# The row factor of the feed-forward norm moved to the gate and up evictions, and the first weight blocks after both residual norms used unsplit

**Trace summary.** One profiled execution on the slowest core, in us unless ns is written; L12 is line 12 of the kernel. 1 busy time (PEld: TensorE's weight loads), 2 busy tenths in 40 slices (PEclk: granted clock), 3 DMA queues, 4 the chain that ended last, 5 costly groups with the idle time before them and its releaser, 6 DMA issues.

```text
span 540.7 us, 8866 instructions; the slowest of 8 cores (531.9 to 540.7 us)
## 1 busy us (share of the span) xinstructions
PE 502.5 (93%) x3504; PEld 452.5 (84%) x3504; DVE 299.9 (55%) x531; ACT 258.2 (48%) x513; POOL 65.4 (12%) x89
## 2 busy tenths in 40 slices
PE   1989898999999898998998699999999999999787
PEld 1767786886887787886997499999999999999687
DVE  1275427351753602867974866666666663443784
ACT  2355654764646433122756565444455444444561
POOL 0000000040041503481100100000000000101300
PEclk9989898999999998999999699999999999999899
DMA  7898454353322443242273045555555555555331
GB/s 201 278 303 290 161 188 162 105 206 105 130 79 79 122 133 98 78 154 82 85 239 125 32 152 167 188 191 169 186 188 170 190 187 170 187 184 169 116 109 52
DMA packets 28730, 83.96 MB, mean 155 GB/s; under 512 B 4112, under 2 KB 7024, under 8 KB 28688
## 3 DMA queue, kind: packets, MB, share of 16 engines
q1 hardware_dynamic: 28688, 83.39, 46.8%
HBM read 82.02 MB, written 1.47 MB: 154 GB/s over the span
## 4 chain that ended last, share of the span: by engine, by line
PE 83%; DVE 6%; ACT 4%; DMA 4%; issue 1%; SPq 1%; POOL 0%; DVEq 0%; ACTq 0%
PE ps L1739 54%; PE ps L1816 8%; PE ps L1787 7%; DMA xk_raw<-in_x_tok 3%; PE ps L1799 2%; PE ps L1795 1%; PE ps L1756 1%; DMA w_raw<-in_w 1%; PE ps L1710 1%; DVE mix L1372 1%; PE ps L1802 1%; PE ps L1839 1%; ACT wh L967 1%; PE ps L1934 1%; PE ps L1762 1%
## 5 line engine op out<-in xcount | busy, mean ns | idle before, releaser
L1739 PE MATMUL ps<-xh,wh 128*128 128x264 f32 (+1 forms) x624 | 184.0, 295 | 9.0 <-DVE xl L1381 8.5
L1319 DVE TENSOR_TENSOR wl<-w_raw,wh 128x1024 fp32r<-128x1024 f32 x106 | 132.3, 1250 | 87.4 <-ACT wh L967 87.0
L1739 PE MATMUL ps<-xl,wh 128*128 128x264 f32 (+1 forms) x624 | 180.5, 289 | 0.0
L1739 PE MATMUL ps<-xh,wl 128*128 128x264 f32 (+1 forms) x624 | 180.3, 289 | 0.0
L1739 PEld LDWEIGHTS ps<-xh,wh 128*128 128x128 f32 x624 | 120.3, 193 | 11.3 <-issue 9.0
L967 ACT ACTIVATE wh<-w_raw 128x1024 fp32r<-128x1024 f32 x106 | 111.2, 1051 | 31.0 <-PE ps L1739 23.9
L1739 PEld LDWEIGHTS ps<-xl,wh 128*128 128x128 f32 x624 | 120.4, 193 | 0.4
L1739 PEld LDWEIGHTS ps<-xh,wl 128*128 128x128 f32 x624 | 119.8, 192 | 0.0
L1787 PE MATMUL ps<-klw,xt_raw 128*128 128x272 f32 x224 | 58.0, 415 | 11.0 <-DMA xt_raw<-in_x_ch 10.9
L1787 PEld LDWEIGHTS ps<-klw,xt_raw 128*128 128x128 f32 x224 | 44.2, 202 | 22.5 <-issue 12.8
L1816 PE MATMUL ps<-kt,xk 128*128 128x256 f32 x224 | 52.9, 391 | 1.6 <-DVE ptl L1420 1.6
(11 more groups left out here) (227 smaller groups left out, 578.8 us busy)
## 6 DMA issues: line engine op xcount, KB each, us to landing
w_raw<-in_w SPq DMA_DIRECT2D x106, 512.0 KB, 3.6
xk_raw<-in_x_tok SPq DMA_DIRECT2D x14, 512.0 KB, 4.8
xk<-in_x_tok SPq DMA_DIRECT2D x28, 256.0 KB, 2.9
xt_raw<-in_x_ch SPq DMA_DIRECT2D x13, 512.0 KB, 3.8
x<-in_x SPq DMA_DIRECT2D x2, 784.0 KB, 12.0
kl_raw<-in_w_kl SPq DMA_DIRECT2D x2, 544.0 KB, 8.5
out_y<-x SPq DMA_DIRECT2D x8, 132.0 KB, 1.7
xt_raw<-in_x_ch SPq DMA_DIRECT2D x2, 256.0 KB, 9.2
```

The lines of the kernel that those rows point to most:

```text
L1319: V.tensor_tensor(wl[s][:], w_raw[s], wh[n % LARGE][:].bitcast(f32), ALU.subtract).then_inc(w_lo, 1)
L1739: mm = MM(out, w[a][:, at * P:at * P + P], o[b], start=(first and x_ == 0), stop=(last and x_ == 2), skip_group_check=True)
```

**Starting point.**

- median of 3 runs: 541.17 us (540.72 to 541.73)
- profiled execution: its own time / span of its slowest core: 542.5 us / 540.7 us
- TensorE products busy: 502.5 us, 93% of the span
- VectorE busy: 299.9 us, 55%
- ScalarE busy: 258.2 us, 48%
- GpSimd busy: 65.4 us, 12%
- chain that ended last: TensorE 83%, VectorE 6%, ScalarE 4%, DMA 4%
- granted TensorE clock, 8 cores: 0.975 to 0.993

**Task.**

```python
def rmsnorm(x, w):
    y = x * rsqrt(mean(x * x, axis=-1) + EPS)
    return y * w
...
mix = concatenate([o_g, o_s]) @ w_out              # 1024 x 1024
h = x + rmsnorm(mix, w_post_mix)                   # norm "M"
f = rmsnorm(h, w_pre_ffn)                          # norm "F"
f = (silu(f @ w_gate) * (f @ w_up)) @ w_down       # 1024 x 2816 twice, 2816 x 1024
h = h + rmsnorm(f, w_post_ffn)                     # norm "P"
h = h + sigmoid(h @ w_ple_gate) * (p @ w_ple_proj) # 1024 x 1024
```

**Patch.** The weight column of norm F is multiplied into `x` by ScalarE (`scale`) as soon as the residual is added, and the row factor `rs` is multiplied in by VectorE when a gate or an up leaves PSUM. The first four gate and up units and the first two `ple` units are read by TensorE as they were loaded (plain float32, one product a block instead of three). Norm F's mean products come after the third of these units. In norm M VectorE adds up six of the eight squares ahead of one mean product; the residual additions, half of them GpSimd's before, are all VectorE's.

```diff
+    if _f == 0:
+        for _h in range(2):
+            for _kind in ("g", "u"):
+                DIRECT.add(len(UNITS))
+                stream(_kind, _kind, [(_m, k) for k in range(HB * _h, HB * _h + HB) for _m in (0, 1)])
...
+DIRECT |= {len(UNITS), len(UNITS) + 1}
 stream("ple", "ple", [(_m, k) for k in range(KM) for _m in (0, 1)])
...
-    if n + LEAD < NU and ahead:
+    if n + LEAD < NU and ahead and n + LEAD not in DIRECT:
         add("split", n + LEAD)
...
         for m in finished(n - 1):
             add("sq", "M", m)
+            add("sum", "M", m)
...
             add("add", "M", k - 1)
+            add("scale", k - 1)
             add("sq", "F", k - 1)
-            add("mean", "F", k - 1)
+    slot(N_PROJ)
+    slot(N_PROJ + 1)
+    add("load", N_PROJ + 2 + RING - 1)
+    add("split", N_PROJ + 2 + LEAD)
+    add("unit", N_PROJ + 2)
+    for k in range(KM):
+        add("mean", "F", k)
     add("root", "F")
-    apply_and_split("F", unit=N_OUT + LEAD)
-    for n in range(N_PROJ, N_GU):
+    add("evict", N_PROJ + 2)
+    for k in range(KM):
+        add("sp", "F", k)
+    for n in range(N_PROJ + 3, N_GU):
         slot(n)
...
-    apply_and_split("P", True, unit=N_DN + LEAD)
+    for k in range(KM + 1):
+        if k < KM:
+            add("apply", "P", k)
+        if k:
+            add("add", "P", k - 1)
+    for k in range(KM):
+        add("sp", "P", k)
...
         # ScalarE, eviction
                     elif u.kind == "g":
                         table(TANHS)
-                        act.wait_ge(unit_done, n + 1)
-                        if g.m >= 2:
-                            act.wait_ge(*evicted(GROUPS[("g", g.m - 2)]))
-                        A_(ta[g.m % 2][:], out, ACT.Tanh, scale=0.5).then_inc(a_tanh, 1)
+                        act.wait_ge(*evicted(g))
+                        wait(act, v_gf2, g.m - 1)
+                        A_(tb[g.m % 2][:], ta[g.m % 2][:], ACT.Tanh, scale=0.5).then_inc(a_tanh, 1)
                     elif u.kind == "u":
-                        act.wait_ge(*evicted(g))
-                        A_(gh[:, g.m, :], tb[g.m % 2][:], ACT.Copy, scale=0.5).then_inc(a_gh, 1)
+                        act.wait_ge(v_gf2, g.m + 1)
+                        A_(gh[:, g.m, :], ta[g.m % 2][:], ACT.Copy).then_inc(a_gh, 1)
...
+                elif what == "scale":
+                    act.wait_ge(*added("M", a[0]))
+                    A_(mix[:, a[0], :], x[:, a[0], OWN], ACT.Copy, scale=cols[:, W_FFN + a[0]:W_FFN + a[0] + 1]
+                       ).then_inc(a_hw, 1)
...
         # VectorE, eviction
                     elif u.kind == "g":
-                        dve.wait_ge(a_tanh, m + 1)
+                        dve.wait_ge(unit_done, n + 1)
                         wait(dve, v_gl, m - 1)
...
-                        V.scalar_tensor_tensor(tb[m % 2][:], ta[m % 2][:], 1.0, out, ALU.add, ALU.mult
+                        V.scalar_tensor_tensor(ta[m % 2][:], out, -0.5, rs[:, 0:N], ALU.mult, ALU.mult
                                                ).then_inc(ev[g.bank], 1)
                     elif u.kind == "u":
+                        dve.wait_ge(a_tanh, m + 1)
+                        V.scalar_tensor_tensor(tb[m % 2][:], tb[m % 2][:], 1.0, ta[m % 2][:], ALU.add, ALU.mult
+                                               ).then_inc(v_s2, 1)
                         dve.wait_ge(unit_done, n + 1)
-                        dve.wait_ge(*evicted(GROUPS[("g", m)]))
+                        dve.wait_ge(v_s2, m + 1)
                         V.tensor_tensor(tb[m % 2][:], tb[m % 2][:], out, ALU.mult).then_inc(ev[g.bank], 1)
+                        dve.wait_ge(*evicted(g))
+                        V.scalar_tensor_tensor(ta[m % 2][:], tb[m % 2][:], -0.25, rs[:, 0:N], ALU.mult, ALU.mult
+                                               ).then_inc(v_gf2, 1)
                         dve.wait_ge(a_gh, m + 1)
-                        V.scalar_tensor_tensor(gl[:, m, :], tb[m % 2][:], 0.5, gh[:, m, :].bitcast(f32), ALU.mult,
-                                               ALU.subtract).then_inc(v_gl, 1)
+                        V.tensor_tensor(gl[:, m, :], ta[m % 2][:], gh[:, m, :].bitcast(f32), ALU.subtract
+                                        ).then_inc(v_gl, 1)
...
         # TensorE, unit
+                    if n in DIRECT:
+                        if u.kind == "ple":
+                            pe.wait_ge(*added("P", k))
+                        else:
+                            pe.wait_ge(a_hw, k + 1)
+                        mm = MM(ps[:, g.bank, 0:N], w_raw[n % RING][:, at * P:at * P + P],
+                                x[:, k, OWN] if u.kind == "ple" else mix[:, k, :], start=first, stop=last,
+                                skip_group_check=True)
+                        continue
```

More of the change, by code:

```diff
@@ L12 @@
 from contextlib import ExitStack
+from itertools import accumulate
 import numpy as np
@@ L100 @@
 OUT_PARTS, OUT_DONE = {}, {}
+DIRECT = set()
 ROT = [6, 7, 5, 2, 4, 3]
@@ L160 @@
             rotate(_kind, _m)
-        if _f == 0:
-            stream(_kind, _kind, [(_m, k) for k in range(KM) for _m in (_f, _f + 1)])
-        else:
+            OUT_PARTS[(_kind, _m)] = KM
+    if _f == 0:
[4 more added lines that the diff above has]
+    else:
+        for _kind in ("g", "u"):
             for _m in (_f, _f + 1):
@@ L180 @@
 NU = len(UNITS)
+SPLIT_COUNT = list(accumulate(n not in DIRECT for n in range(NU)))
 RING, LARGE = 6, 3
@@ L191 @@
 NORMS = ["X", "M", "F", "P"]
+APPLIED = ["X", "M", "P"]
 ADDS = ["M", "P"]
+SUMMED = 6
 ORDER = []
@@ L220, with apply_and_split @@
 Z_AFTER = 2
-def apply_and_split(name, add_to_x=False, unit=None):
+def apply_and_split(name):
     for i in range(KM + 2):
@@ L230, in apply_and_split @@
             add("apply", name, i)
-        if add_to_x and 1 <= i <= KM:
-            add("add", name, i - 1)
         if i >= 2:
             add("sp", name, i - 2)
-        if i == HB and unit is not None:
-            add("split", unit)
 def schedule():
@@ L373, in schedule @@
             add("mean", "M", m)
-    add("split", N_OUT - 1 + LEAD)
     add("root", "M")
@@ L552, in build @@
         a_sqx, v_sqx = sem("a_sqx"), sem("v_sqx")
-        a_sq, t_ms, a_root, v_newt, v_nm, p_res = (sem("a_sq"), sem("t_ms"), sem("a_root"), sem("v_newt"),
-                                                  sem("v_nm"), sem("p_res"))
+        a_sq, t_ms, a_root, v_newt, v_nm, v_sum, a_hw = (sem("a_sq"), sem("t_ms"), sem("a_root"), sem("v_newt"),
+                                                        sem("v_nm"), sem("v_sum"), sem("a_hw"))
+        v_s2, v_gf2 = sem("v_s2"), sem("v_gf2")
         a_hi, v_lo = sem("a_hi"), sem("v_lo")
@@ L606, in norm_at @@
         def norm_at(name, k):
-            return NORMS.index(name) * KM + k + 1
+            return APPLIED.index(name) * KM + k + 1
         def added(name, k):
-            return (p_res, v_res)[k % 2], (ADDS.index(name) * KM + k) // 2 + 1
+            return v_res, ADDS.index(name) * KM + k + 1
         def squared(name, k):
-            return ((a_sqx, v_sqx)[k % 2], k // 2 + 1) if name == "X" else (a_sq, norm_at(name, k) - KM)
+            return ((a_sqx, v_sqx)[k % 2], k // 2 + 1) if name == "X" else (a_sq, (NORMS.index(name) - 1) * KM + k + 1)
         def sq_out(name, k):
@@ L625, in t_ms_at @@
         def t_ms_at(name, k):
-            before = NORMS.index(name) * KM
-            return before + (2 if k == KM - 1 else 1) if name == "P" else before + k + 1
+            if name == "X":
+                return k + 1
+            if name == "M":
+                return KM + (KM - SUMMED + 1 if k == KM - 1 else k + 2 - SUMMED)
+            before = KM + KM - SUMMED + 1
+            return before + k + 1 if name == "F" else before + KM + (2 if k == KM - 1 else 1)
         def width(name):
@@ L704, in build @@
         zeroed = [Sd, kdec, ke2, lr_s[0], lr_s[1]]
-        N_SET = len(zeroed) + 3
+        N_SET = len(zeroed) + 4
         block = ctx.enter_context(nc.Block())
@@ L901, in p1d @@
                     TT(la_sum[i % 2][:], la_sum[(i - 1) % 2][:], la[i % 2][:], ALU.add).then_inc(p_la, 1)
-            def residual(name, k):
-                gp.wait_ge(v_nm, norm_at(name, k))
-                TT(x[:, k, OWN], x[:, k, OWN], mix[:, k, :], ALU.add).then_inc(p_res, 1)
             def sum_squares(name, k):
@@ L944, in step @@
                     p1d(*a)
-                elif what == "add" and a[1] % 2 == 0:
-                    residual(*a)
             for item in ORDER:
@@ L1011, in squares @@
                     act.wait_ge(t_ms, t_ms_at("M", KM - 1))
+                    act.wait_ge(v_sum, SUMMED - 1)
                 elif name == "P" and k >= 3:
@@ L1025, in root @@
                 act.wait_ge(t_ms, t_ms_at(name, KM - 1))
-                wait(act, v_nm, i * KM)
+                if name != "X":
+                    act.wait_ge(v_nm, {"M": KM, "F": 2 * KM, "P": 2 * KM}[name])
+                if name == "P":
```

(48 more changed lines are left out.)

**Predicted.** The prediction took a closed ring of waits between VectorE and ScalarE to bound the gates and ups in TensorE's place: 541.2 + 24 + 1.5 - 2 = 564.7 us, given as 564 us, range 553 to 573 us.

**After the run.** New time over old: 1.048, so slower.

The changed kernel takes 567.68 us (566.96 to 568.17), the kernel before 541.45 us in the same comparison: ratio 1.048, 95% interval 1.0453 to 1.0507, so 26.2 us more.

A forecast was written before the change was run, and what follows sets the result against it.

The forecast's parts named there:

- The ring: Gates and ups: VectorE and ScalarE wait for each other in turn; four units take 14.0 us instead of 11.6, +24 us.
- The norms before the gates: Up to the second pair's start: first gate block some 9 us earlier, but longer blocks and queued evictions, +1.5 us net.
- The end: At the last norm: without operand splits between the additions, the weight split comes some 2 us sooner, -2 us.
- slack in the ring: Gates and ups: TensorE stays the limit at 11.6 us, both norms give back 3 us each, 535 us; chance of faster 0.06.

**Why the prediction was right, and which of its terms was mis-sized.**

The measured time was 567.68 us, 26.2 us above 541.45 us; the prediction said 564 us, in a range of 553 to 573 us.

*The ring.* The prediction held that each gate or up eviction would now make ScalarE wait for VectorE, with the next weight split queued behind, so that the two engines would go round in turn, 3.0 us for a gate, 4.0 us for an up, 14.0 us for two of each instead of 11.6 us, +24 us over ten such groups. The trace after shows 3.00, 4.02 and 14.04 us, and from the third gate's tanh to the last rounded copy of an up, nine whole groups and most of a tenth, 137.4 us instead of 113.6: +23.8 us. This is the main cause, and two runs show it from both sides: with the same instructions in an order that lets ScalarE round the next weights before it evicts, the kernel takes 541.05 us (26.6 us less, TensorE back at 11.60 us for four units); with only the new evictions put into the kernel before, 566.48 us (25.0 us more). Leaving out one 0.43 us operation of the ring took 10.2 us, as 22 ups of 0.47 us each would (10.3 us). The Trainium skill, Perfetto Trace Analysis, § Optimizing Scalar/DVE Operations, says that where Scalar and Vector aren't saturated but cause bubbles on other engines, breaking up instructions may let work be completed sooner. The trace shows such bubbles (18.0 us of TensorE's waits for VectorE's split, with VectorE 54% and ScalarE 45% busy); here no instruction had to be broken up, since another order of the same ones took the bubbles away.

*The norms before the gates.* This term was mis-sized. The prediction had the first gate block some 9 us earlier and, as an estimate without a working, a net cost of 1.5 us when the second pair of gates starts. The first block did come earlier relative to the output projection's first eviction, by 8.0 us on the two cores whose granted clock stayed full there and by 5.3 us on the six others, but the third gate's tanh came 49.1 us after that eviction instead of 41.5 us (medians of the cores), +7.6 us. What the estimate left out stands ahead of the first gate block: the mean product of norm M, the norm behind the output projection, waits for VectorE's sum of six squares, TensorE stands still for 3.34 us to be spared five mean products of some 0.5 us each (four took 1.94 us with the sum undone), and on six cores then runs at a lower granted clock. With that sum alone undone the third gate's tanh came at 44.2 us and the kernel took 563.87 us, 3.8 us less. From the projection's first eviction to the first rounded copy of an up, it was 38.9 us then, 41.1 us with the sum on the two cores at full clock and 43.8 us on the six: 2.2 us for the wait, less what the sum spares, and 2.7 us more for the clock. The other part, some 3 us, also appears with the new evictions alone (44.5 us). There the first two ups are evicted one behind the other between two weight splits, and their copies start 2.27 us apart instead of 1.26; that the longer evictions of these two ups make all of this part is argued and not shown.

*The end.* The prediction gave back 2 us at norm P, the norm behind the down product, as the weight split behind it would come 2 us sooner. It came 2.7 us sooner (10.2 us after the norm's first VectorE operation instead of 12.9 us), and the stretch gave back 3.9 - 1.2 = 2.7 us. In the down product 2.2 us came back that the prediction did not have: TensorE starts it 5.3 us before the last rounded copy of an up (463.8 against 469.1 us on the slowest core), where before it was 0.8 us (428.87 against 429.64 us on that core), and two more waits for VectorE's split, 0.84 us each, take part of the gain back.

The sum is 7.6 + 23.8 - 2.2 - 2.7 = 26.5 us by the traces against 26.2 us by the times. The forecast came as near as it did partly by luck: the norm term was 6.1 us too small, and 2.9 us came back at the down product and the end that it did not count on. What the prediction named as the strongest way to a faster kernel, slack in the ring, was not there: from the second pair on, 14.04 us held to a few hundredths from one group to the next. And the gain that the change could have is small even so: with the ring opened, 541.05 us is 0.14% below the kernel before. Opening the ring and leaving norm M as it was together was not tried; if the two differences add, it would be near 541.05 - 3.8 = 537 us, an estimate.

**What to carry to other kernels.**

When an engine's eviction comes to depend on another engine, walk both programs round in order and add up one turn from start-to-start times: if the turn is longer than what the pacing engine needs, it sets the pace at any busy share, and each operation in it costs in full. Before giving up the change, look whether the waiting half can stand one slot later, behind the work that the other engine needs. A sum that spares the pacing engine short products can cost more than it spares if its last addend arrives while that engine stands and waits: here it cost 2.2 us even where the clock stayed full.

**What the runs showed of the hardware that was not expected.**

One wait of 3.34 us on TensorE was followed, on six of the eight cores, by a unit mostly at the lower of the two clocks (1.2 GHz, where full is 2.4 GHz): the 7 us behind the wait show a mean granted clock of 0.60 on the slowest core and 1.00 on cores 0 and 1, with the same wait. The stretch from the output projection's first eviction to the first rounded copy of an up was 41.1 us on those two cores and 43.7 to 44.0 us on the six, so 2.7 us hang on which clock the chip grants after a wait of the same length. In the kernel before, a wait of 4.26 us at the end of norm F was followed by the lower level on all eight cores (0.54 to 0.70 over the next 5 us). The Trainium skill, Perfetto Trace Analysis, § Matmul Optimizations, says that the matmul engine scales its power with its utilisation and that matmuls should therefore run back to back in batches; the granted clock of the six cores agrees, and that of the other two shows that one such gap need not cost it.

An unsplit float32 block took 0.45 us (24 blocks from 298.14 to 308.89 us at full granted clock), the three products of a split block 0.36 us (eight blocks in 2.9 us): the unsplit one is a quarter slower on TensorE, so it has to win more than that by not waiting for a split. No run used the unsplit blocks alone, so whether they did is not shown.
